# The shared expert's gate and up run once over 256 tokens, behind the router logits of both token tiles

**Profiler page.** One profiled execution on the slowest core, in us unless ns is written; L12 is line 12 of the kernel. 1 busy time (PEld: TensorE's weight loads), 2 busy tenths in 40 slices (PEclk: granted clock), 3 DMA queues, 4 the chain that ended last, 5 costly groups with the idle time before them and its releaser, 6 DMA issues.

```text
span 1806.3 us, 28175 instructions
## 1 busy us (share of the span) xinstructions
PE 1727.2 (96%) x10622; PEld 971.9 (54%) x10688; DVE 558.0 (31%) x1254; ACT 466.5 (26%) x1037; POOL 45.3 (3%) x49
## 2 busy tenths in 40 slices
PE   5999999999999999999979999998999999999995
PEld 3476775745445544544535777665445445544542
DVE  0013333423333233333232133234333333333335
ACT  2012230222323323233220222121323323223232
POOL 2000000200000000000010000011000000000000
PEclk8999899899999999999989999999999999999998
DMA  9834563779999999999773258364999999999990
GB/s 341 317 117 152 222 233 128 308 280 381 371 379 378 371 380 371 377 370 376 283 253 140 94 186 318 120 271 194 374 380 375 374 372 383 371 373 378 376 362 24
DMA packets 116104, 535.22 MB, mean 296 GB/s; under 512 B 8928, under 2 KB 8976, under 8 KB 66128
## 3 DMA queue, kind: packets, MB, share of 16 engines
q1 hardware_dynamic: 114096, 529.54, 75.9%
q0 software_dynamic: 1952, 4.93, 0.9%
HBM read 533.39 MB, written 1.05 MB: 296 GB/s over the span
## 4 chain that ended last, share of the span: by engine, by line
PE 93%; DVE 3%; issue 1%; DMA 1%; ACT 1%; SPq 1%; DVEq 0%; PEldq 0%; ACTq 0%
PE ps L498 91%; DMA cst<-in_constants 1%; PE ps L866 1%; PE ps L693 1%; SPq L381 1%; DVE mid L1268 0%; PE ps L868 0%; PE ps L566 0%; DVE wide L1190 0%; ACT mid L913 0%; DVE wide L1178 0%; ACT wide L913 0%; PE ps L893 0%; DVE wide L1176 0%; DVE bst L1180 0%
## 5 line engine op out<-in xcount | busy, mean ns | idle before, releaser
L498 PE MATMUL ps<-ring,mid 128*64 128x512 f32 (+1 forms) x2208 | 524.1, 596 | 8.5 <-DVE mid L1293 4.7
L498 PEld LDWEIGHTS ps<-ring,mid 128*64 128x64 f32 (+1 forms) x2208 | 176.7, 141 | 333.5 <-issue 331.8
L498 PEld LDWEIGHTS ps<-mid,wide 128*128 128x128 bf16 x3168 | 211.8, 147 | 71.5 <-issue 51.9
L498 PE MATMUL ps<-ring,small 128*64 128x512 f32 x1024 | 233.8, 598 | 0.0
L498 PE MATMUL ps<-mid,wide 128*128 128x128 bf16 x3168 | 220.4, 226 | 5.7 <-DVE mid L1284 5.7
L498 PE MATMUL ps<-uT,ring 128*128 128x256 f32 (+1 forms) x1024 | 214.9, 369 | 0.5 <-ACT wide L913 0.5
L498 PEld LDWEIGHTS ps<-uT,ring 128*128 128x128 f32 x1024 | 181.2, 200 | 29.3 <-issue 8.1
L498 PE MATMUL ps<-wide,small 128*128 128x512 bf16 x726 | 178.4, 378 | 6.9 <-ACT wide L913 3.1
L913 ACT ACTIVATE wide<-ps,wslot 128x512 bf16<-128x512 f32 x128 | 87.9, 687 | 290.5 <-PE ps L498 290.5
L913 ACT ACTIVATE small<-ps 128x256 f32<-128x256 f32 (+2 forms) x160 | 64.8, 405 | 355.4 <-PE ps L498 293.9
L1320 DVE SCALAR_TENSOR_TENSOR wide<-ps,wslot,wide 128x512 f32<-128x512 f32 x128 | 96.1, 750 | 142.3 <-ACT wide L913 142.3
(11 more groups left out here) (144 smaller groups left out, 956.3 us busy)
## 6 DMA issues: line engine op xcount, KB each, us to landing
ring<-in_w_exp_gate SPq DMA_DIRECT2D x128, 1024.0 KB, 8.7
ring<-in_w_exp_up SPq DMA_DIRECT2D x128, 1024.0 KB, 10.7
ring<-in_w_exp_down SPq DMA_DIRECT2D x128, 1024.0 KB, 8.2
ring<-in_w_ada SPq DMA_DIRECT2D x56, 1024.0 KB, 8.0
ring<-in_w_in SPq DMA_DIRECT2D x40, 1024.0 KB, 13.8
ring<-in_w_o SPq DMA_DIRECT2D x8, 1024.0 KB, 13.2
ring<-in_w_br_fox SPq DMA_DIRECT2D x4, 1024.0 KB, 14.9
ring<-in_w_br_dil SPq DMA_DIRECT2D x4, 1024.0 KB, 6.7
```

The costliest lines, as they stand in the source:

```text
L498: return nc.tensor.matmul(dst, lhsT, rhs, start=start, stop=stop, **kw)
```

**Starting point.**

| | us |
|---|---|
| time, median of 3 (lowest to highest) | 1808.83 (1805.49 to 1812.89) |
| span of the profiled execution | 1806.3 |
| TensorE busy with matmuls | 1727.2 (96%) |
| VectorE busy | 558.0 (31%) |
| ScalarE busy | 466.5 (26%) |
| GpSimd busy | 45.3 (3%) |
| share of TensorE in the chain that ended last | 93% |
| all matmuls that read `uT` and `ring` (input, gates, shared), 1024 records | 214.9 |

**Computes.**

```python
def swiglu(h, w_gate, w_up, w_down):
    return (jax.nn.silu(h @ w_gate) * (h @ w_up)) @ w_down

def moe(h, w_router, router_bias, w_eg, w_eu, w_ed, w_sg, w_su, w_sd):
    scores = jax.nn.sigmoid(h.astype(jnp.float32) @ w_router.astype(jnp.float32))   # 1024 -> 64
    ...                                        # group-limited top 8 of 64, weights gw
    routed = routed_experts(h, eidx, gw.astype(h.dtype), w_eg, w_eu, w_ed)
    return routed + swiglu(h, w_sg, w_su, w_sd)                                     # shared: 1024 -> 256 -> 1024

for l in range(DEPTH):                         # DEPTH = 2
    mod = cs @ w_ada[l] + b_ada[l]             # shift, scale and gate of both halves
    ...
    u = (x * (1.0 + sc2) + sh2).reshape(B * S, D)
    y = moe(u, w_router[l], ...)
    x = layer_norm(DN_ALPHA * x + (1.0 + g2) * y, ln_g[l, 1], ln_b[l, 1])
```

**Patch.** The transposes of x tile 1 and the reductions move ahead of the logits of tile 0; the logits of tiles 0 and 1 follow one another; gate and up then run once with all 256 tokens as moving columns, in place of 128 twice. The results lie in the same places of the same banks.

```diff
                 n = SHARED_AT
+                modulated(1, 0)
+                transpose_x(1, 1)
+                for v in (0, 1):
+                    next_reduced(v)
                 for tt in range(TT):
                     if tt:
-                        transpose_x(1, 1)
-                        for v in (0, 1):
-                            next_reduced(v)
-                    modulated(1, tt)
-                    tokens = slice(tt * P, tt * P + P)
+                        modulated(1, 1)
                     for t in range(KT):
-                        m = mm(ps[4][:, tt * NE:tt * NE + NE], uT[:, t, tokens], wrt[:, t, :], t == 0, t == KT - 1)
+                        m = mm(ps[4][:, tt * NE:tt * NE + NE], uT[:, t, tt * P:tt * P + P], wrt[:, t, :], t == 0, t == KT - 1)
                         if freed and t < KT - 1:
                             free(m)
                     m.then_inc(logits_ready, 1)
-                    if tt == 0:
-                        landed(n)
-                    for g, bank in enumerate((5, 2)):
-                        for ft in range(2):
-                            for t in range(KT):
-                                m = mm(ps[bank][:, ft * S + tt * P:ft * S + tt * P + P], gu_view(slot_of(n))[:, g, t, ft:FF:2],
-                                       uT[:, t, tokens], t == 0, t == KT - 1)
+                landed(n)
+                for g, bank in enumerate((5, 2)):
+                    for ft in range(2):
+                        for t in range(KT):
+                            m = mm(ps[bank][:, ft * S:ft * S + S], gu_view(slot_of(n))[:, g, t, ft:FF:2], uT[:, t, :],
+                                   t == 0, t == KT - 1)
                 m.then_inc(shgu_ready, 1)
                 freed.extend((slot_of(n), slot_of(n) + 1))
```

**Effect.** About level: a run takes 0.28% more time than it did.

The change made the kernel slightly slower: 1816.01 us (median of 20 runs, 1811.71 to 1821.05) against 1811.26 us (20 runs, 1804.71 to 1817.12), a ratio of 1.0028 with a 95% interval of 1.0017 to 1.0038, or 3 to 7 us.

A forecast was written before the change was run, and what follows sets the result against it. TensorE's own work was taken as the bound up to the shared gate and up; 2.8 us less per layer, partly given back through the clock, left 0.6 to 4.2 us over two layers: 1806 us, range 1801.5 to 1811.

The forecast's parts named there:

- Bound by TensorE's own work up to the end of the shared gate and up: From the next layer's modulation sums to the rank counts, TensorE never pauses over 0.8 us; its end releases ScalarE's SiLU.
- Width saves 2.8 us per layer: Shared gate and up: 64 records of 256 columns, about 13.8 us, replace 128 of 128 columns, 7.76 + 8.81 us.
- The clock returns about 5.5 us behind the reductions: Logits behind the one-column reductions: about 6.4 us against 5.65, no 1.05 us start penalty, net gain near 2.1 us per layer.
- the prediction's second case: Clock waits for the wide matmuls: logits take 7.2 us, gate and up product 14.8, gain 0.3 us per layer.
- The routing's head start buys nothing: VectorE's routing chain starts some 6 us earlier, but its next step still waits for the SiLU; gain nothing.
- The gather of the expert tokens moves with the SiLU: Behind the shared gate and up: split of x, collision with GpSimd and gather move with the SiLU, unchanged.
- The strongest way to slower: Clock at 1.2 GHz through the whole 256-column product: 13.8 us more per layer, about 1835 us; held unlikely.

**Why the prediction was wrong.**

The prediction was 1806 us, a small gain or none, with a range of 1801.5 to 1811; the kernel took 1816.0 us against 1811.3.

The main cause is TensorE's clock. It falls during the reductions of the next layer's modulation sums, matmuls of one column. In the kernel before, it was then at 1.2 GHz for 10.2 us per layer; in the changed kernel for 17.1 us, because the router logits of both tiles now follow the reductions and it came back only within the wide product behind them. The change therefore gave back more than the wider product saved. With the reductions written 128 columns wide, so that the clock never falls there, the changed kernel took 1807.4 us in place of 1816.0 and the kernel before 1807.2 in place of 1811.3: of the loss of 4.75 us, 0.24 were left, which is within the noise, and the change is no gain either.

Point by point:

- **Bound by TensorE's own work up to the end of the shared gate and up.** Held: the SiLU still ends its wait on TensorE, with 14.58 us of ScalarE's idle time before it.
- **Width saves 2.8 us per layer (16.57 to 13.8), before the clock is reckoned with.** Mis-sized. At full clock the merged product took 13.88 us and the two separate ones 15.34, so width alone is worth 1.46 us; nearly all the rest of the 2.8 was the clock's penalty on the second product (8.81 against 7.75), which comes off only if the clock is back in time.
- **The clock returns about 5.5 us behind the reductions, or else soon after wide matmuls start.** This is the step that failed. The return came some 11.6 us behind the reductions (329.2 to 340.8 us). In the kernel before, 16 records of logits lay in between and the clock was back about 2.3 us into the product, 5.8 us behind the reductions; with 32 it was back 4.7 us into it. The logits took 7.07 us, as in the prediction's second case, in which the clock waits for the wide matmuls (7.2), but the product took 16.36 where that case allowed 14.8. That case was also added up a little high: 5.65 + 16.57 less 7.2 + 14.8 is a gain of 0.2 us, not 0.3. Counted from the start of one step to the start of the next, the products took 16.2 us in both kernels, and the logits 6.86 against 5.28: all of the width's gain was gone, and 1.6 us more. I took one distance from one trace and used it for another order of work.
- **The routing's head start buys nothing.** Held: VectorE waited 8.95 us for the SiLU instead of 1.40.
- **The gather of the expert tokens moves with the SiLU, its own length unchanged.** Failed: it took 4.62 us instead of 3.19 and 3.16 in the two layers. TensorE pauses for 2.9 us ahead of it; the clock was still at 1.00 in the pause and at 0.59 over the first 4 us behind it. With 1.88 us of surplus matmuls put into that pause the gather took 3.16 us. The pause is in the kernel before as well, and there the clock stayed up in both profiled layers. With 128-column reductions the kernel before had the dip in one layer of two (4.29 us). The changed kernel and its three variants that kept this pause (wide reductions, gate and up not merged, tile 0's logits ahead) had it in all eight layers. Why one is spared and the other not, these runs don't show, and so it is open how much of this part belongs to the change.
- **The strongest way to slower: the clock stays at 1.2 GHz through the whole wide product, 13.8 us more per layer.** It named this mechanism. The first 4.7 of 16.2 us of the product ran at 1.2 GHz, and it took 2.3 us more than at full clock (16.2 against 13.88). I had set the case aside as unlikely rather than put its middle into the sum.

The sum as measured in the two profiled executions, from the first modulation sum to the first expert matmul: 1.8 us more per layer up to the gather, 1.46 more in the gather, 6.6 us for two layers. The timed ratio says 3 to 7. Which of the shorter dips an execution has also counts: with surplus matmuls in the pause ahead of the gather, the long dip stayed and the stretch was still 1.5 us per layer longer, yet the two kernels took 1810.9 and 1810.6 us, because a dip at the first expert matmuls (1.7 us per layer) was then missing in the changed kernel alone.

Does it hold without the merge? With the new order alone, gate and up still per tile, the kernel took 1817.9 us; with the merge but tile 0's logits left ahead of the reductions, 1811.1 against 1812.2 for the kernel before in the same comparison (ratio 1.0001, 0.9985 to 1.0018). So the order carries the loss. The merge is worth about 1 us per layer in the traces, which can't be told from nothing in the total.

On this, "TensorE: Matmul & The Clock Gate" of the Trainium skill says, under "What's actually happening", that "the default state is throttled, and activity releases the throttle". The return agrees with it: 0.50 behind the reductions, and 1.00 again 4.7 us into the wide product. The fall came while the profile showed TensorE busy without a gap (5.00 of 5.00 us at 0.50, from 324 to 329 us). Its section "HAM oscillation — how this bites in real kernels" tells of waits between batches of matmuls that put the clock back, so that the next batch starts slow. The gather at 4.62 us behind a 2.88 us pause, and at 3.16 with the pause part filled, resembles that case, with two differences: the gather began at full clock, which fell in its first microsecond, and in the kernel before the same pause was followed by no fall in the gather.

**What to carry to other kernels.**

Before moving small matmuls, look at the granted clock where they are and where they will be: here the narrow logits matmuls cost nearly twice as much behind something that had lowered it (3.66 against 1.99 us), and with twice as many of them the wide matmuls that followed were at the low clock for longer (4.7 against 2.3 us). Where an instruction costs the same whatever its width, as the reductions here, writing it wider can be a way of keeping the clock up. When an edit that removes a cost makes a changed kernel faster, make the same edit to the kernel before: it took 8.6 us off the one and 4.1 off the other, and only the difference speaks of the change. And compare equal stretches of two traces before total spans: here 4.7 of 11.3 us lay outside the part that was changed.

**What the runs showed of the hardware.**

- 32 reduction records of one column took 7.66 us, of 128 columns 7.79 us, and those of one column went equally slowly on either side of the fall of the clock. They are back to back and show as 100% busy in the profile, and still the clock fell 2.0 to 4.2 us into them, in both layers of all six kernels that had them so; with 128 columns it never did (two kernels, both layers). Busy time in the profile alone doesn't tell whether the clock will hold.
- The stretch at 1.2 GHz that began in these reductions lasted 10.2 us in both layers of the three kernels with 16 logits records behind them, and 17.1 us in both layers of the three with 32.
- At full clock a float32 record of the gate and up took 0.119 us at 128 columns and 0.217 us at 256: 9% less per column.
- Attention halves of the same program differ by steps of about 3 us between executions: layer 0, from the first transpose to the modulation sums, 269.2, 272.2, 272.9 or 275.7 us, at a mean granted clock of 0.98, 0.97, 0.97 and 0.96. Steps of that size are a likely part of the spread of 1805 to 1817 us of the kernel before, which was profiled only once, so this is not shown.
